# Transposing the gated u one head later, and splitting the output's first weights ahead of the memory values'

### Which function is being tuned?

```python
def mixer(xn, w_in, gm_v_norm_g, w_spatial, b_spatial, head_norm_g, w_out):
    ...
    a_out = head_rms(spatial_gating(u, gv, gm_v_norm_g, w_spatial, b_spatial)).reshape(b, s, GM_WIDTH)
    sb = stick_breaking_attention(q, k, v).transpose(0, 2, 1, 3)
    b_out = head_rms(sb).reshape(b, s, SB_WIDTH)
    merged = jnp.concatenate([a_out, b_out], axis=-1) * head_norm_g
    return merged @ w_out

def cross_attention(hn, mem_n, w_cq, w_ckv, w_co):
    ...
    kv = (mem_n @ w_ckv).reshape(b, m, 2, X_HEADS, X_HEAD_DIM)
    k, v = kv[:, :, 0], kv[:, :, 1]
    ...

def reference(...):
    ...
        h = h + mixer(xn, w_in[l], gm_v_norm_g[l], w_spatial[l], b_spatial[l], head_norm_g[l], w_out[l])
        hn = rms_norm(h, norm_cross_g[l])
        mem_n = rms_norm(mem, norm_mem_g[l])
        h = h + cross_attention(hn, mem_n, w_cq[l], w_ckv[l], w_co[l])
    ...
```

### Which lines change?

The output's first units and the first unit of the memory values trade their numbers (15, 16, 14 become 14, 15, 16), and with them the order in which they are loaded and split. Unit 14 now lies in place 6, 15 in place 7, and 16 in place 1. VectorE scales the gated u one head later, behind the low parts of head 6's attention weights, and TensorE transposes it in head 7, behind the products of `attend(6)`, instead of in head 6. The low parts of the memory values' first unit come behind the last sums of squares.

```diff
-U_K, U_V, U_Q, U_GVA, U_U, U_GVB, U_K2, U_OUT_A, U_OUT_B, U_CQ, U_CO, U_FF = 0, 2, 4, 6, 7, 9, 10, 15, 18, 20, 26, 30
-U_V2 = (14, 17, 24, 25)
+U_K, U_V, U_Q, U_GVA, U_U, U_GVB, U_K2, U_OUT_A, U_OUT_B, U_CQ, U_CO, U_FF = 0, 2, 4, 6, 7, 9, 10, 14, 18, 20, 26, 30
+U_V2 = (16, 17, 24, 25)
...
@@ block.sync
-            for u in (U_K2 + 2, U_OUT_A, U_K2 + 3, U_V2[0], U_OUT_A + 1):
+            for u in (U_K2 + 2, U_OUT_A, U_K2 + 3, U_OUT_A + 1, U_V2[0]):
                 load_unit(u)
@@ block.scalar
-                    weight_hi(act, U_V2[0], 0)
+                    weight_hi(act, U_OUT_A, 0)
                 if h == 6:
-                    weight_hi(act, U_V2[0], 1)
-                    weights_hi(act, U_OUT_A)
+                    weight_hi(act, U_OUT_A, 1)
+                    weights_hi(act, U_OUT_A + 1)
                 if h == 7:
                     merged_hi(0)
-                    weight_hi(act, U_OUT_A + 1, 0)
+                    weight_hi(act, U_V2[0], 0)
                     merged_hi(1)
-                    weight_hi(act, U_OUT_A + 1, 1)
+                    weight_hi(act, U_V2[0], 1)
@@ block.vector
                 if h == 5:
-                    group_scale(U[:, :], RA, GROUPS, RSTD_A, a_scaled)
                     group_sum(SO[:, 0:4], SQO[:, quarts[0]], 4, o_sq, 1, o_summed)
                 if h == 6:
+                    group_scale(U[:, :], RA, GROUPS, RSTD_A, a_scaled)
+                    weight_lo(dve, U_OUT_A, 0)
                     group_scale(O[:, quarts[0]], RO[:, 0:4], 4, RSTD_O0, o_scaled)
                     nc.vector.tensor_copy(MEM_WIDE[:, :, :], wide(RSM, P)).then_inc(wide_made, 1)
-                    weight_lo(dve, U_V2[0], 0)
                 if h == 7:
-                    weight_lo(dve, U_V2[0], 1)
+                    weight_lo(dve, U_OUT_A, 1)
                     merged_lo(0)
+                    weight_lo(dve, U_OUT_A + 1, 0)
+                    merged_lo(1)
                     dve.wait_ge(wide_turned, 3)
                     nc.vector.tensor_copy(RM[:, :], PS[:, 3, quarts[0]]).then_inc(rows_copied, 1)
-                    weight_lo(dve, U_OUT_A, 0)
-                    merged_lo(1)
-                    weight_lo(dve, U_OUT_A, 1)
-            weight_lo(dve, U_OUT_A + 1, 0)
             mem_keys_lo(6)
             weight_lo(dve, U_OUT_A + 1, 1)
             group_sum(SO[:, 4:8], SQO[:, quarts[1]], 4, o_sq, 2, o_summed)
+            weights_lo(dve, U_V2[0])
             weights_lo(dve, U_V2[1])
@@ block.tensor
-                if h == 6:
+                if h == 7:
                     pe.wait_ge(a_scaled, 1)
                     turn(lambda g: U[:, tok(g)], 5, range(4), range(4)).then_inc(mt_turned, 1)
-                if h == 7:
                     pe.wait_ge(wide_made, 2)
```

More of the change, by code:

```diff
@@ L44 @@
 KB = 1024
-U_K, U_V, U_Q, U_GVA, U_U, U_GVB, U_K2, U_OUT_A, U_OUT_B, U_CQ, U_CO, U_FF = 0, 2, 4, 6, 7, 9, 10, 15, 18, 20, 26, 30
-U_V2 = (14, 17, 24, 25)
+U_K, U_V, U_Q, U_GVA, U_U, U_GVB, U_K2, U_OUT_A, U_OUT_B, U_CQ, U_CO, U_FF = 0, 2, 4, 6, 7, 9, 10, 14, 18, 20, 26, 30
+U_V2 = (16, 17, 24, 25)
 N_UNITS = U_FF + 4 * FG
-W_USED = [0, 4, 7, 6, 2, 10, 12, 15, 16, 14, 20, 21, 24, 26, 27, 30, 31]
-PLACE = {0: 0, 1: 1, 2: 2, 3: 3, 4: 0, 5: 1, 6: "A", 7: 0, 8: 1, 9: "B", 10: 0, 11: 1, 12: 3, 13: 0, 14: 1, 15: 6, 16: 7, 17: 0,
+W_USED = [0, 4, 7, 6, 2, 10, 12, 14, 15, 16, 20, 21, 24, 26, 27, 30, 31]
+PLACE = {0: 0, 1: 1, 2: 2, 3: 3, 4: 0, 5: 1, 6: "A", 7: 0, 8: 1, 9: "B", 10: 0, 11: 1, 12: 3, 13: 0, 14: 6, 15: 7, 16: 1, 17: 0,
          18: 4, 19: 5, 20: 6, 21: 7, 22: 4, 23: 5, 24: 0, 25: 1, 26: 6, 27: 7, 28: 4, 29: 5}
```

### What did one profiled run look like?

How to read it: one execution, slowest core, us unless ns; L and a number is a source line. 1 busy time by engine, 2 the same in 40 slices (tenths; PEclk the granted TensorE clock), 3 DMA queues, 4 the chain that set the end, 5 groups by cost and what they waited for, 6 DMA issues and landing times.

```text
span 334.7 us, 4564 instructions; the slowest of 8 cores (330.9 to 334.7 us)
## 1 busy us (share of the span) xinstructions
PE 323.2 (97%) x1754; PEld 279.3 (83%) x1754; DVE 257.4 (77%) x300; ACT 238.7 (71%) x341; POOL 33.3 (10%) x38
## 2 busy tenths in 40 slices
PE   6999999999999999997999999999999999999993
PEld 5888888888888899996989988997778888888882
DVE  2772405997666998998688788869879997868794
ACT  4675923765868688589356597688789978777862
POOL 1000020000000053438010010000140000000000
PEclk9999999999999999999899999999999999999998
DMA  7999907114749360670379869958999999999911
GB/s 201 314 309 352 333 1 253 55 71 158 220 161 300 106 251 2 175 265 17 144 259 303 287 244 285 325 188 317 278 317 268 335 345 349 347 345 338 363 71 64
DMA packets 12549, 77.91 MB, mean 233 GB/s; under 512 B 1520, under 2 KB 1648, under 8 KB 4208
## 3 DMA queue, kind: packets, MB, share of 16 engines
q1 hardware_dynamic: 12240, 77.40, 69.8%
q10 hardware_dynamic: 288, 0.22, 0.2%
HBM read 77.09 MB, written 0.52 MB: 232 GB/s over the span
## 4 chain that ended last, share of the span: by engine, by line
PE 86%; DVE 8%; ACT 2%; DMA 1%; POOL 1%; issue 0%; POOLq 0%; ACTq 0%
PE ps L1247 24%; PE ps L1249 24%; PE ps L1248 24%; PE ps L1253 5%; PE ps L1287 3%; PE ps L1290 2%; DVE w_lo L393 2%; PE ps L1293 2%; DVE one_minus_beta L1010 2%; DMA gains_and_bias<-small 1%; PE ps L1382 1%; DVE a_T L350 1%; POOL row_stats L547 1%; DVE u_gated L1028 1%; PE ps L1324 1%; PE ps L1325 1%
## 5 line engine op out<-in xcount | busy, mean ns | idle before, releaser
L393 DVE TENSOR_TENSOR w_lo<-w_raw,w_hi 128x1024 fp32r<-128x1024 f32 (+1 forms) x78 | 112.5, 1476 | 28.0 <-ACT w_hi L345 27.8
L345 ACT ACTIVATE w_hi<-w_raw 128x1024 fp32r<-128x1024 f32 (+1 forms) x78 | 94.6, 1258 | 16.6 <-DMA w_raw<-weights 16.5
L1247 PE MATMUL ps<-w_hi,h_T 128*128 128x512 f32 x80 | 32.1, 401 | 0.0
L1247 PE MATMUL ps<-w_hi,xT_hi 128*128 128x512 f32 x80 | 31.5, 394 | 0.0
L1249 PE MATMUL ps<-w_hi,h_T 128*128 128x512 f32 x80 | 31.3, 391 | 0.0
L1248 PE MATMUL ps<-w_lo,h_T 128*128 128x512 f32 x80 | 31.2, 390 | 0.0
L1249 PE MATMUL ps<-w_hi,xT_lo 128*128 128x512 f32 x80 | 31.2, 390 | 0.0
L1248 PE MATMUL ps<-w_lo,xT_hi 128*128 128x512 f32 x80 | 31.2, 390 | 0.0
L1247 PE MATMUL ps<-w_hi,ff_hidden_T 128*128 128x512 f32 (+1 forms) x68 | 25.7, 378 | 0.0
L1249 PE MATMUL ps<-w_hi,ff_hidden_T 128*128 128x512 f32 (+1 forms) x68 | 25.6, 377 | 0.0
L1248 PE MATMUL ps<-w_lo,ff_hidden_T 128*128 128x512 f32 (+1 forms) x68 | 25.6, 377 | 0.0
(11 more groups left out here) (228 smaller groups left out, 765.5 us busy)
## 6 DMA issues: line engine op xcount, KB each, us to landing
w_raw<-weights SPq DMA_DIRECT2D x47, 1024.0 KB, 8.7
w_ahead<-weights SPq DMA_DIRECT2D x10, 1024.0 KB, 8.9
x_rows<-x_rows SPq DMA_DIRECT2D x4, 1024.0 KB, 19.8
x_and_key_weights<-first SPq DMA_DIRECT2D x7, 512.0 KB, 9.7
x_later<-x_later SPq DMA_DIRECT2D x4, 512.0 KB, 16.3
w_raw_A<-weights SPq DMA_DIRECT2D x1, 1024.0 KB, 5.0
w_raw_B<-weights SPq DMA_DIRECT2D x1, 1024.0 KB, 9.5
memT<-mem_t SPq DMA_DIRECT2D x1, 1024.0 KB, 10.2
```

The costliest lines, as they stand in the source:

```text
L345: return nc.scalar.activation(out, src, ACT.Copy)
L393: dve.tensor_tensor(piece(W_LO, u, j), raw_piece(u, j), f32(piece(W_HI, u, j)), ALU.subtract).then_inc(w_lo, 1)
L1247: mm(out, s_hi, m_hi, start=first, stop=False)
```

### What were the times without the change?

| | before |
|---|---|
| median of 3 runs | 336.61 us |
| lowest run | 336.52 us |
| profiled execution, its own time | 336.51 us |
| its span on the slowest core (core 7) | 334.7 us |
| spans of the 8 cores | 330.9 to 334.7 us |
| mean granted TensorE clock of the cores | 0.988 to 0.997 |
| TensorE busy | 323.2 us, 97% |
| VectorE busy | 257.4 us, 77% |
| ScalarE busy | 238.7 us, 71% |
| GpSimd busy | 33.3 us, 10% |
| mean DMA rate over the span | 233 GB/s |

### Did it help?

New time over old: 0.9891, so faster.

The change makes the kernel 1.1% faster. The ratio of the times, after to before, is 0.9891 with a 95% interval of 0.9864 to 0.9917; against 336.61 us before, that is 332.9 us. Single executions after took 332.48, 332.93 and 333.55 us; two more, of 351.6 and 352.0 us, in which two cores of one die ran at a granted clock of 0.91, are left out of the ratio and make the plain median, 342.28 us, say nothing.

A forecast was written before the change was run, and what follows sets the result against it. It took TensorE, busy 97% of the span, as the bound. Head 6 gives back 4.3 us, the transposes in head 7 cost about 0.5 us, sum minus 3.8 us: 332.8 us, range 331.3 to 335.4.

The forecast's parts named there:

- What bounds the stretch: Around head 6 TensorE is busy 97% of the span; its longest wait, 2.4 us before the gated u's transpose, goes.
- The size: Head 6 gives back 4.3 us; the four transposes return in head 7 for about 0.5 us: minus 3.8 us.
- The slow pace as part of the price: Head 6 behind the standstill: 5.3 us from the transpose on, against 3.35 plus some 0.5 without slow pace.
- The scaling in its new place: VectorE's scaling starts near 157 us after GpSimd's weighing, takes well under 1 us, ends before TensorE asks near 160.
- The weights that trade places: ScalarE and VectorE have room for the traded weights; ScalarE stood 4.95 us before head 7's copies.
- The feed-forward part: Later, weight loads set ScalarE's pace (1.42 us waiting for one), but move earlier with TensorE.
- The way to a slower time: Low parts late for output's first units or memory values; TensorE stands twice, about 2 us each; late feed-forward loads: 338 us.

### Why was the prediction right?

The main cause of the measured outcome: TensorE stood 2.4 us in head 6 for VectorE's scaling of the gated u, and on five of eight cores, the slowest among them, ran at half its clock for a while afterwards. The change removes both. With the wait left where it was and only filled with useless work, the slow clock went and some 1.6 us with it; the rest of the 3.7 us gained, about 2 us, is then the standstill itself. With the transpose alone moved one head later the kernel took 333.69 us (0.9903 of before); with the whole change the ratio was 0.9891.

The prediction said 332.8 us, in a range of 331.3 to 335.4; 332.9 us by the ratio, and 332.5 to 333.6 in single executions, lie in it.

- **What bounds the stretch.** It read TensorE's waits and named one wait, 2.4 us, as what the change acts on. Right: it is gone on all eight cores, and taking away only this wait by moving only the transpose brought a ratio of 0.9903.
- **The size.** It took 4.3 us off head 6, by comparing the time that the memory's key products took there with that in the head before, and not by the wait alone. Measured on the slowest core: 9.65 us became 5.33, that is 4.32 us. It added 0.5 us for the four transposes in head 7; they took 0.43. The net of 3.8 us predicted stands against 3.7 us by the ratio, and against 4.1 us in the span of the slowest core, of which 0.19 us were there before the stretch began.
- **The slow pace as part of the price.** It counted 1.4 us of slow work as a consequence of the standstill. With the wait filled by 20 useless transposes the slow pace was gone from all eight cores and the kernel was 0.48% faster (interval 0.26 to 0.69%), although the gated u came no sooner. The cause is shown and not only argued. The prediction took this term from the one core that was slowest in the profile, without knowing how often a core is slowed; three of the eight cores were not, and on them the change saves 2.85 us in head 6 (8.18 to 5.33). It held because the slowest core was a slowed one in all 16 executions of the kernel before beside the experiments, by its granted clock of 0.987 to 0.991.
- **The scaling in its new place.** It had the scaling start after GpSimd's weighing, take "well under 1 us" and be done before TensorE asks near 160 us. It took 1.16 us: it began 0.6 us before the weighing had ended. This step missed in start and size. It cost nothing, as the scaling ended at 157.5 and was wanted at 160.4.
- **The weights that trade places.** It held that both engines had room for the trade. Right: TensorE stood for none of the traded weights. With the old order and the other two moves the ratio was 0.9888, so the trade brought no gain that was measured, to within about 1 us.
- **The feed-forward part.** It held that the loads would move earlier with TensorE. Right: the weight loads of that part began 4.05 us sooner (247.88 us after, 251.93 before), and from head 7's transposes to the end it took 0.41 us more than before, all of it the moved transposes.
- **The way to a slower time** was low parts coming late for the output or the memory values. Neither wait appeared on any core of the changed kernel; the nearest is the memory values', with 0.4 us to spare on core 7.

After the same 2.4 us standstill, the eight cores of the kernel before took 3.8, 5.3 or 6.7 us for the same work, and no core was slowed there where the standstill was 0.2 or 0.5 us. The Trainium skill's page "TensorE: Matmul & The Clock Gate", in its section on what is actually happening, says that "the default state is throttled, and activity releases the throttle", and that the chip's look at the activity runs freely instead of starting with the kernel. The traces agree with the first: on core 7 the granted clock was 0.50 behind the standstill and 1.00 again from about 161 us. The second would let cores differ behind the same wait, as they did; no run here shows it by itself.

The scaling ended about 0.55 us after GpSimd's weighing, whether it began 1.9 us before that end (2.48 us long) or 0.6 us before it (1.15 and 1.16 us long). The Trainium skill's page "SBUF — State Buffer", in its section on the two separate sides, says that a VectorE operation with two SBUF inputs and a GpSimd operation that reads SBUF exclude each other for the whole instruction. The traces agree: the weighing kept its 1.99 or 2.00 us in all three, and the scaling stretched to end 0.55 us behind it.

### What carries over to other kernels?

Price a wait of TensorE by the stretch around it, compared with a neighbouring stretch that does the same work without the wait: here 4.3 us hung on a wait that the profile prints as 2.4, and only the 0.4 us of the transposes themselves came back elsewhere. Look at the granted clock behind the wait, and on every core, since the slowest core sets the time and may be one that lost its clock. When an operation looks long, ask when it ends and not how long it is: shortening this scaling from 2.48 to 1.15 us brought nothing, while asking for its result one head later brought the gain.

### What did the runs show of the hardware?

At this place in head 6 a standstill of 2.4 us was enough to lose TensorE's clock on 9 of the 16 cores that had it in profiled executions (5 in the kernel before, 4 with the scaling alone moved); none of the 32 cores in the other four profiles, which stood 0.5 us there or less, lost it there. It cost 1.4 to 1.6 us on eight of the nine, and 2.9 us on one. Filling the standstill with 20 transposes of the identity avoided that part of the cost.

A shorter standstill can do it too. Near the start of the kernel TensorE waits for the high part of a weight, for a different time on each core. Where it stood 1.80 us (core 1 with the transpose alone moved) and 1.82 us (core 0 with the old order of the weights), the granted clock was then 0.50 from about 8 us to between 11 and 12 us; where it stood 1.6 to 1.7 us, on three other cores of the experiments, it was not. Core 1's row, and a window behind it (its length, the busy us and instructions of TensorE, its weight loads, VectorE, ScalarE and GpSimd, then the granted clock, the DMA share and GB/s):

```profile
7.06 1.17 PE L1287 MATMUL ps<-xT_hi,w_hi 128*128 128x512 f32 x4 [1.80 <-ACT w_hi L345]
```

```profile
9.00:10.00 1.00, 1.00 (x4) 0.74 (x3) 1.00 (x2) 0.00 (x0) 0.00 (x0) 0.50 1.10 291
```
